# Depthwise convolution of a diffusion layer: split fp32r matmuls replaced by plain fp32 matmuls, tap matrices built ten groups ahead

**Profile.** The page is one execution under the profiler, slowest core; times in us unless marked ns, Lnnn a source line. Parts: engine busy times, 40 slices in busy tenths (PEclk is TensorE's granted clock), DMA queues, the critical chain, the costliest instruction groups (busy, mean ns, idle before and its releaser), DMA issues.

```text
span 1068.6 us, 14714 instructions
## 1 busy us (share of the span) xinstructions
PE 855.6 (80%) x4137; PEld 717.0 (67%) x4138; DVE 642.5 (60%) x772; ACT 402.7 (38%) x524; POOL 419.3 (39%) x384
## 2 busy tenths in 40 slices
PE   0259999899899557999923899999999999989700
PEld 0148888788789555888723688777877787777500
DVE  1885567677675695545457577747454345357448
ACT  2240211102000115444320687747454444457432
POOL 3263023323431684222212366626432433245436
PEclk9959899999898778999955899999999999999955
DMA  8806331332321021121572699989665655574183
GB/s 293 305 3 193 126 112 60 128 93 63 121 79 40 6 87 70 60 74 64 216 279 95 222 357 360 373 317 341 246 223 193 257 219 196 193 286 152 67 346 152
DMA packets 49371, 188.85 MB, mean 177 GB/s; under 512 B 15794, under 2 KB 15922, under 8 KB 32946
## 3 DMA queue, kind: packets, MB, share of 16 engines
q1 hardware_dynamic: 42418, 166.84, 42.9%
q0 software_dynamic: 6912, 21.50, 5.8%
HBM read 171.02 MB, written 20.45 MB: 179 GB/s over the span
## 4 chain that ended last, share of the span: by engine, by line
PE 66%; DVE 11%; issue 7%; POOL 6%; DMA 4%; ACT 3%; SPq 1%; POOLq 1%; ACTq 0%; DVEq 0%
PE ps L1784 5%; PE ps L1786 5%; PE ps L1785 5%; PE ps L1825 4%; PE ps L1980 4%; PE ps L2004 4%; PE ps L1981 3%; PE ps L1985 3%; PE ps L1982 3%; PE ps L1983 3%; PE ps L1984 3%; PE ps L2006 3%; PE ps L2005 3%; PE ps L1875 3%; PE ps L1877 3%
## 5 line engine op out<-in xcount | busy, mean ns | idle before, releaser
L1046 ACT ACTIVATE pr_hi<-raw_gu 128x1024 fp32r (+1 forms) x128 | 132.2, 1057 | 85.1 <-PE ps L1985 53.7
L1478 DVE TENSOR_TENSOR pr_lo<-raw_gu,pr_hi 128x1024 fp32r<-128x1024 f32 x96 | 115.5, 1244 | 64.3 <-ACT pr_hi L1046 63.9
L653 POOL TENSOR_TENSOR mx<-taps_hi,eye 128x640 fp32r<-128x640 f32 x64 | 89.9, 1426 | 121.4 <-PE ps L1827 121.3
L779 POOL TENSOR_TENSOR pr_lo<-raw_gu,pr_hi 128x1024 fp32r<-128x1024 f32 x32 | 78.6, 2457 | 138.0 <-ACT pr_hi L1046 131.3
L1825 PE MATMUL ps<-mx,ut_hi 128*128 128x256 f32 x320 | 92.3, 380 | 25.9 <-DVE ut_lo L1255 17.1
L1784 PE MATMUL ps<-wi_hi,sp_hi 128*128 128x512 f32 x256 | 103.6, 405 | 0.1
L1475 DVE TENSOR_TENSOR pr_lo<-raw_d,pr_hi 128x1024 fp32r<-128x1024 f32 x48 | 64.6, 1378 | 63.9 <-ACT pr_hi L1040 63.9
L1785 PE MATMUL ps<-wi_lo,sp_hi 128*128 128x512 f32 x256 | 101.4, 396 | 0.0
L1786 PE MATMUL ps<-wi_hi,sp_lo 128*128 128x512 f32 x256 | 101.3, 396 | 0.0
L946 ACT ACTIVATE pre<-pre 128x256 f32<-128x256 f32 x32 | 13.3, 417 | 211.5 <-DVE pre L1291 211.5
L1825 PEld LDWEIGHTS ps<-mx,ut_hi 128*128 128x128 f32 x320 | 71.8, 224 | 28.5 <-DVE ut_lo L1255 18.1
(11 more groups left out here) (239 smaller groups left out, 1948.3 us busy)
## 6 DMA issues: line engine op xcount, KB each, us to landing
raw_d<-in_w_down SPq DMA_DIRECT2D x32, 1024.0 KB, 6.9
raw_gu<-in_w_gate SPq DMA_DIRECT2D x32, 1024.0 KB, 5.7
raw_gu<-in_w_up SPq DMA_DIRECT2D x32, 1024.0 KB, 7.0
ada_stage<-in_w_ada SPq DMA_DIRECT2D x64, 256.0 KB, 2.7
stage<-in_w_in SPq DMA_DIRECT2D x8, 1024.0 KB, 5.8
y_all<-y_rows SPq DMA_DIRECT2D x8, 1024.0 KB, 12.1
ada_first<-in_w_ada SPq DMA_DIRECT2D x3, 2048.0 KB, 19.2
xv<-in_x SPq DMA_DIRECT2D x4, 1024.0 KB, 17.9
```

What stands on the lines that cost most here:

```text
L1046: act.activation(pr_hi[:, slot_, :].rearrange("p (g n) -> p g n", g=2), raw_gu[:, bass.ds(q, 1), :, k, :].rearrange("p o g n -> p (o g) n" ...
L1478: dve.tensor_tensor(pr_lo[:, slot_, :].rearrange("p (g n) -> p g n", g=2), raw_gu[:, bass.ds(q, 1), :, k, :].rearrange("p o g n -> p (o g) ...
```

**Timings so far.**

| | before |
|---|---|
| time, median of 3 runs | 1070.44 us |
| the profiled execution: its time / its span | 1070.35 us / 1068.6 us |
| TensorE busy | 855.6 us (80%), 4137 matmul records |
| VectorE busy | 642.5 us (60%), 772 |
| ScalarE busy | 402.7 us (38%), 524 |
| GpSimd busy | 419.3 us (39%), 384 |
| mean granted TensorE clock | 0.904 of full speed |

**Task.**

```python
def depthwise_conv(u, w, b):
    y = lax.conv_general_dilated(u, w[:, None, :], window_strides=(1,), padding='SAME',
                                 dimension_numbers=('NWC', 'WIO', 'NWC'),
                                 feature_group_count=u.shape[-1])
    return y + b

def conv_module(h, w_in, b_in, w_dw, b_dw, ln_g, ln_b, w_out, b_out):
    a, gt = jnp.split(h @ w_in + b_in, 2, axis=-1)
    u = a * jax.nn.sigmoid(gt)
    u = depthwise_conv(u, w_dw, b_dw)          # 31 taps
    u = jax.nn.silu(layernorm(u, ln_g, ln_b))
    return u @ w_out + b_out

y = conv_module(modulate(x, g_mix_pre, sh1, sc1), ...)
x = x + ga1 * rmsnorm(y, g_mix_post)
tokens = modulate(x, g_ffn_pre, sh2, sc2)
f = grouped_moe(tokens, ...)                   # 16 experts, two per token
x = x + ga2 * rmsnorm(f, g_ffn_post)
```

**Patch.** The convolution keeps u and the tap matrices in plain fp32: one matmul of 128 columns a tap block instead of a pair of 256 and 128 columns, one result part instead of two, no low parts. GpSimd alone builds the tap matrices, in ten slots instead of four that run on over the quarters. Taps and conv biases have two buffers each and are loaded by the sync queue, as is the projection's bias. One VectorE addition takes four groups out of PSUM in place of two additions for every two. The last quarter's moments are taken partly between these additions, VectorE makes all low parts of w_out, and the column matmuls (`columns`) move behind part of the convolution.

```diff
-QH = QG // CG
 ND = 5
 NM = ND * NT
 PAD = 2
-MSLOTS = 4
+MSLOTS = 10
 
...
-        mx = seq("mx", [P, MSLOTS, ND, 2, P], F32R)
+        mx = seq("mx", [P, MSLOTS, ND, P], F32)
         u = seq("u", [P, 2, QG, NT * GC], F32)
-        ut_hi = seq("ut_hi", [P, 2, BG, P + 2 * PAD], F32R)
-        ut_lo = seq("ut_lo", [P, 2, BG, P + 2 * PAD], F32R)
-        taps_raw = seq("taps_raw", [P, QG, NM], F32)
-        taps_hi = seq("taps_hi", [P, QG, NM], F32R)
-        taps_lo = seq("taps_lo", [P, QG, NM], F32R)
+        ut = seq("ut", [P, 2, BG, P + 2 * PAD], F32)
+        taps = seq("taps", [P, 2, QG, NM], F32)
         bin_row = seq("bin_row", [P, 2 * CQ], F32)
-        bdw_row = seq("bdw_row", [P, CQ], F32)
+        bdw_row = seq("bdw_row", [P, 2, CQ], F32)
         acc = seq("acc", [P, D], F32)
...
+            def load_bin(q):
+                if q > 0:
+                    sp.wait_ge(pre_done, NT * q)
+                sp.dma_start(bin_row[:, :], b_in[q:q + 1, :].partition_broadcast(P)).then_inc(brow_loaded, 16)
+
+            def load_bdw(q):
+                if q >= 2:
+                    sp.wait_ge(v_done, ONE + QB * (q - 1))
+                sp.dma_start(bdw_row[:, q % 2, :], b_dw[0:1, q * CQ:q * CQ + CQ].partition_broadcast(P)
+                             ).then_inc(bdw_loaded[q % 2], 16)
+
+            load_bin(0)
+            load_bdw(0)
+            load_bdw(1)
+            sp.wait_ge(const_made, 5)
             load_taps(0)
+            load_taps(1)
...
-                    if q > 0 and n == 4:
-                        sp.wait_ge(taps_split, 2 * q)
-                        load_taps(q)
+                    if q >= 2 and n == 4:
+                        load_bdw(q)
+                    if 1 <= q < NQ - 1 and n == 12:
+                        sp.wait_ge(m_done, QG * q)
+                        load_taps(q + 1)
                     load_ada(q, n)
+                if q < NQ - 1:
+                    load_bin(q + 1)
 
...
             def make_m(q, g):
 
-                if g < MSLOTS:
-                    pool.wait_ge(conv_done, ONE + QG * q)
-                else:
-                    pool.wait_ge(conv_done, QG * q + (ONE + g - MSLOTS + 1))
-                pool.tensor_tensor(mx[:, g % MSLOTS, :, 0, :].rearrange("p d (i c) -> p d i c", i=NT),
-                                   taps_hi[:, g, :].bitcast(F32).rearrange("p (d i) -> p d i", d=ND).unsqueeze(3)
+                n = QG * q + g
+                if g == 0:
+                    pool.wait_ge(taps_loaded[q % 2], 128 * (q // 2) + 128)
+                if n >= MSLOTS:
+                    pool.wait_ge(conv_done, ONE + n - MSLOTS + 1)
+                pool.tensor_tensor(mx[:, n % MSLOTS, :, :].rearrange("p d (i c) -> p d i c", i=NT),
+                                   taps[:, q % 2, g, :].rearrange("p (d i) -> p d i", d=ND).unsqueeze(3)
                                    .to_broadcast([P, ND, NT, GC]),
                                    eye16[:, :].unsqueeze(1).unsqueeze(1).to_broadcast([P, ND, NT, GC]),
-                                   ALU.mult).then_inc(mhi_done, 1)
-
-            def split_taps(q):
-                pool.wait_ge(taps_loaded, 128 * q + 128)
-                pool.wait_ge(mlo_done, ONE + QG * q)
-                pool.tensor_tensor(taps_hi[:, :, :], taps_raw[:, :, :], ones[:, 0:1].unsqueeze(1).to_broadcast([P, QG, NM]),
-                                   ALU.mult).then_inc(taps_split, 1)
-                pool.wait_ge(taps_split, 2 * q + 1)
-                pool.tensor_tensor(taps_lo[:, :, :], taps_raw[:, :, :], taps_hi[:, :, :].bitcast(F32),
-                                   ALU.subtract).then_inc(taps_split, 1)
-
-            def load_bin(q):
-                pool.wait_ge(pre_done, NT * q)
-                pool.dma_start(bin_row[:, :], b_in[q:q + 1, :].partition_broadcast(P)).then_inc(brow_loaded, 16)
-
-            def load_bdw(q):
-                pool.wait_ge(v_done, QH * q + ONE)
-                pool.dma_start(bdw_row[:, :], b_dw[0:1, q * CQ:q * CQ + CQ].partition_broadcast(P)).then_inc(bdw_loaded, 16)
-
+                                   ALU.mult).then_inc(m_done, 1)
...
+            pool.wait_ge(eye_made, NT)
             for q in range(NQ):
-                split_taps(q)
                 for g in range(QG):
-                    if q == 0 and g == MSLOTS:
-                        load_bin(1)
                     make_m(q, g)
-                if q + 2 < NQ:
-                    load_bin(q + 2)
-                if q + 1 < NQ:
-                    load_bdw(q + 1)
-
-
-
-            def split_wout(k):
-
-                pool.wait_ge(wo_hi_done, k + 1)
-                pool.tensor_tensor(sp_lo[:, k, :], stage[:, 1, 1024 * (k % 2):1024 * (k % 2) + 1024],
-                                   sp_hi[:, k, :].bitcast(F32), ALU.subtract).then_inc(wo_lo_done[1], 1)
...
-            def ut(q, b):
-
-                act.wait_ge(ut_tr, QB * q + (ONE + b + 1))
-                if b < 2:
-                    act.wait_ge(conv_done, ONE + QG * q)
-                else:
-                    act.wait_ge(conv_done, QG * q + (ONE + BG * (b - 1)))
-                act.activation(ut_hi[:, b % 2, :, PAD:PAD + P],
-                               ps[:, UT[b % 2], :].rearrange("p (g a) -> p g a", g=BG), ACT.Copy).then_inc(uthi_done, 1)
+            def turned(q, b):
+
+                n = QB * q + b
+                act.wait_ge(ut_tr, ONE + n + 1)
+                if n >= 2:
+                    act.wait_ge(conv_done, ONE + BG * (n - 1))
+                act.activation(ut[:, b % 2, :, PAD:PAD + P],
+                               ps[:, UT[b % 2], :].rearrange("p (g a) -> p g a", g=BG), ACT.Copy).then_inc(ut_done, 1)
...
-            ut(NQ - 1, 0)
-            ut(NQ - 1, 1)
             split_wout(0)
+            turned(NQ - 1, 0)
             split_wout(1)
-            ut(NQ - 1, 2)
+            turned(NQ - 1, 1)
             split_wout(2)
-            ut(NQ - 1, 3)
             split_wout(3)
+            turned(NQ - 1, 2)
             split_wout(4)
             split_wout(5)
+            turned(NQ - 1, 3)
+            split_wout(6)
+            split_wout(7)
...
-            def convolved(q, h):
-
-                vo = xv[:, :, q * CQ + CG * GC * h:q * CQ + CG * GC * (h + 1)].rearrange("p i (g c) -> p g i c", g=CG)
-                vp = ps[:, CV[h % 2], :].rearrange("p (g s i c) -> p g s i c", g=CG, s=2, i=NT)
-                dve.wait_ge(bdw_loaded, 16 * q + 16)
-                dve.wait_ge(conv_done, QG * q + (ONE + CG * (h + 1)))
-                dve.tensor_tensor(vo, vp[:, :, 1], bdw_row[:, CG * GC * h:CG * GC * (h + 1)]
-                                  .rearrange("p (g c) -> p g c", g=CG).unsqueeze(2)
-                                  .to_broadcast([P, CG, NT, GC]), ALU.add).then_inc(vb_done, 1)
-                dve.wait_ge(vb_done, QH * q + (h + 1))
-                dve.tensor_tensor(vo, vp[:, :, 0], vo, ALU.add).then_inc(v_done, 1)
+            def convolved(q, b):
+
+                n = QB * q + b
+                vo = xv[:, :, q * CQ + BG * GC * b:q * CQ + BG * GC * (b + 1)].rearrange("p i (g c) -> p g i c", g=BG)
+                dve.wait_ge(bdw_loaded[q % 2], 16 * (q // 2) + 16)
+                dve.wait_ge(conv_done, ONE + BG * (n + 1))
+                dve.tensor_tensor(vo, ps[:, CV[b % 2], :].rearrange("p (g i c) -> p g i c", g=BG, i=NT),
+                                  bdw_row[:, q % 2, BG * GC * b:BG * GC * (b + 1)]
+                                  .rearrange("p (g c) -> p g c", g=BG).unsqueeze(2)
+                                  .to_broadcast([P, BG, NT, GC]), ALU.add).then_inc(v_done, 1)
...
-                    if i == 0:
-                        ut(p, 0)
-                        ut(p, 1)
-                    else:
+                    if i > 0:
                         gate(q, i - 1)
                     if q == NQ - 1:
-                        dve.wait_ge(v_done, ONE + 2 * QH)
+                        dve.wait_ge(v_done, ONE + 2 * QB)
                         quarter_moments(i, 0)
                         quarter_moments(i, 1)
-                    if 0 < i < NT - 1:
-                        h = i - 1
-                        convolved(p, h)
-                        make_m(p, BG + CG * h)
-                        make_m(p, BG + CG * h + 1)
-                        if i in (2, 4):
-                            ut(p, i // 2 + 1)
+                    if i in (3, 5, 7):
+                        convolved(p, i // 2 - 1)
                 if q < NQ - 1:
                     split_lo(q + 1, 2)
                     split_lo(q + 1, 3)
-                convolved(p, QH - 2)
-                convolved(p, QH - 1)
                 gate(q, NT - 1)
+                convolved(p, QB - 1)
 
             p = NQ - 1
-            first_m(p)
-            ut(p, 0)
-            ut(p, 1)
             column(p)
             dve.wait_ge(modc_done, ONE + NQ)
             dve.tensor_tensor(vcol[:, 0, :], modc[:, 0, :], col[:, 2, :], ALU.mult).then_inc(vcol_done, 1)
```

(141 more changed lines are left out.)

1 line of the change is left out of this document (removed).

**Estimate beforehand.** TensorE was taken to bound the kernel in the quarters, while the last convolution waited on VectorE. Quarters 2 us, last quarter 24 us and fewer moments behind it 2 us sum to 28 us: 1042 us, range 1030 to 1058 us.

**After the run.** The edit saved 4.0% of the run time.

The kernel takes 1028.08 us (median of 4 runs, 1026.33 to 1030.02) against 1070.85 us of the kernel before beside it: a ratio of 0.960, 95% interval 0.958 to 0.962, or 42.8 us less. The forecast was 1042 us, range 1030 to 1058 us.

A forecast was written before the change was run, and what follows sets the result against it.

The forecast's parts named there:

- The last part: Last quarter's convolution: starts at about 350 us, ends about 374 us instead of 398.5, 24 us won; fewer moments behind, 2 us.
- The quarters together: 2 us won.: Quarters' convolutions: two waits of 3.4 us go, against matmuls costing 1.6 us more in each quarter; 2 us won.
- two stands of 3.4 us: Start of a quarter's convolution: TensorE's waits of 3.4 us for u's low part, two of which go.
- 1.6 us more of matmuls: Each quarter's convolution: 80 blocks at an estimated 0.25 us per plain fp32 matmul, against 0.23 us a pair.
- the overhead added for short ones: Convolution matmuls of 128 columns: estimate raised from 0.23 us to 0.25 us for the overhead of short matmuls.
- The strongest other side: Convolution: plain fp32 weights do not load behind short matmuls, 0.43 us a block, 1087 us; slower by over 0.2% given 0.10.

**Why the forecast was right in direction and too small.**

**The main cause.** The change took TensorE off a chain between two other engines, and off their pace. Before, GpSimd could begin a part's tap matrices only when the last result of the part before had been read, split the taps first, and then built beside VectorE, which built the low parts and wrote u's low part; TensorE's first convolution matmul came behind all of that, and in the last part its later ones waited for VectorE's matrices too. With this work put back on both engines and the new matmuls kept, the kernel took 1054.27 us against 1028.08 us: 26.2 of the 42.8 us. With the old order of the column matmuls and the last gating put back too it took 1062.09 us (1059.22 to 1064.72), another 7.8 us. Neither half does it alone to that extent: GpSimd with four slots, a later start and two more operations cost 9.2 us, VectorE's work in the last part 12.6 us, VectorE's work at the head of the quarters nothing (1027.88 us). In the last part the two together cost 24.5 us to the first matmul with w_out (71.6 against 47.1 us), a little more than the sum of the two, 21.5 us.

Most of it is pace and not the head: 6.4 of these 24.5 us lie ahead of the convolution's first matmul, 18.1 us between it and the last result read. The windows of that convolution, before the change, after it, and with both engines' work put back (from and to us, length, then busy time and count of TensorE, its weight loads, VectorE, ScalarE, GpSimd; granted clock of TensorE; DMA share, GB/s):

```profile
362.20:398.10 35.90, 27.02 (x168) 25.91 (x168) 30.15 (x35) 5.10 (x6) 28.07 (x16) 0.79 0.14 51
```

```profile
335.60:356.20 20.60, 20.55 (x170) 20.36 (x168) 19.42 (x22) 7.58 (x9) 14.02 (x8) 0.92 0.29 103
```

```profile
345.40:384.00 38.60, 25.41 (x168) 24.34 (x168) 35.86 (x38) 5.09 (x6) 26.72 (x15) 0.82 0.16 55
```

TensorE is busy for all of it only after the change. The run with both engines' work put back is 2.8 us longer here than the kernel before, as VectorE carries the change's moments and low parts of w_out besides; so the 26.2 us are not an exact share.

**The last part.** That it would start earlier and run shorter was right. The forecast had a start 12 us earlier, a convolution of 24 us in place of 36 us, and 2 us behind it: 26 us. Read: 13.8 us between the last projection matmul and the convolution, 20.6 us of convolution in place of 35.9 us, 2.4 us behind it, 31.5 us in all. Part of the early start is the order: the first batch of u is turned already between the last groups of the part before. With the old order put back, on top of both engines' work, the convolution started 5.2 us later after the last projection matmul (21.8 against 16.6 us).

**The step that failed: "The quarters together: 2 us won."** They gave 12.8 us by the end of the last projection. The forecast set two stands of 3.4 us that go against 1.6 us more of matmuls in each of three quarters. The term was mis-sized in three places. First and most, a plain fp32 matmul was put at 0.25 us and 1.6 us a quarter was charged for it; it takes 0.22 us a block, less than the pair's 0.23 us. Against a gain of 0.6 us that is 2.2 us a quarter, 6.5 us for the three (an estimate from these block times). With the pair back alone the first matmul with w_out came only 1.6 us later, so this is a small gain and not a cost. The estimate's own basis, a quarter of a matmul of 512 columns, gave 0.23 us; the overhead added for short ones isn't in the trace. Second, only the stand of 3.4 us was counted, not the clock behind it. The windows of the kernel before show it at the head of the fourth quarter's convolution (columns as in the windows above):

```profile
286.00:289.40 3.40, 0.02 (x1) 0.00 (x0) 2.43 (x6) 1.39 (x3) 0.00 (x0) 1.00 0.45 143
289.40:292.40 3.00, 3.00 (x15) 3.00 (x15) 3.00 (x6) 0.00 (x0) 0.64 (x1) 0.53 0.51 74
```

After the stand the granted clock is 0.53 for 3 us, close to the lower level of 1.2 GHz, and the first two groups take 3.93 us (289.40 to 293.33) in place of the 2.25 us of two groups at full clock: 1.7 us more in each full quarter. Stand, clock and cheaper blocks (80 times 0.007 us) are 3.5 (from start to start), 1.7 and 0.6 us, 5.8 us a quarter, where 5.7 and 5.3 us were read. Third, 1.6 us came before any convolution: the first quarter's projection ended at 121.34 in place of 122.95 us, in all seven profiles with the change's loads on the sync queue (120.9 to 121.3 us). TensorE's first long wait, for VectorE's sum of the first loads, is 41.6 us after the change in place of 43.8 us. That is seen, not tested. The three make 11.5 us, where the term missed 10.8 us.

**The strongest other side.** It had plain fp32 weights not loading behind such short matmuls, 0.43 us a block and 1087 us. (Its own terms, 48 us of TensorE work against 26 us, give 1092 us.) It did not happen: a block took 0.22 us, and the weight load of the plain matmuls has a median of 192 ns, that of the projection's fp32r matmuls 188 ns. The Trainium skill, in "TensorE: Matmul & The Clock Gate", section "Weight-path perf modes — Fast Weight Load (FWL) and DoubleRow", says that fast weight load, a faster way to load a matmul's weights, is off for FP32; the block time of 0.22 us shows no price of it at this shape.

**What was given back.** Behind w_out the kernel takes 654.0 us in place of 651.7 us. 2.1 us of that is one wait of TensorE for a low part of w_down (6.8 in place of 4.7 us). The kernels that come late to this point have 651.9 and 652.2 us, those that come early 653.8 to 655.5 us; why wasn't tested.

**Still open.** With both engines' work and the order put back, 9.3 us to the kernel before are left (1062.09 against 1071.38 us). The two profiled executions are 6.2 us apart. Of that 2.1 us lie at the start, 0.3, 0.5 and 2.6 us in the three parts beside a projection and 1.3 us in the last part, and behind w_out the kernel before is 0.5 us shorter. The last part's 1.3 us hide more: ahead of its convolution the kernel before takes 2.1 us more and behind it 2.4 us more, in it 3.3 us less. The single reading of PSUM, the matmuls and the smaller loads share the rest, and were not told apart. That GpSimd builds ten matrices ahead rather than four was not timed by itself.

**What to carry to other kernels.**

A stand of TensorE at the head of a stage is priced by the whole chain that ends it and by the clock behind it, not by the operation that releases it: putting back VectorE's work at the head of the quarters, which the wait names, alone, cost nothing here. Where the operands of a later stage depend only on weights, build them ahead across the stage's border, with double-buffered inputs, and keep the second builder off; in the last part the two builders together cost 24.5 us. Look beyond the stand at the head to the pace of the builders behind it: the last convolution, with no projection beside it to hide them, became 15.3 us shorter, and its start came 13.8 us earlier.

**What the runs showed of the hardware.**

A plain fp32 matmul of 128x128 by 128 columns takes 0.22 us from start to start at full clock (20 records of ten matmuls in 2.14 to 2.23 us), where an fp32r pair of 256 and 128 columns takes 0.23 us.

GpSimd and VectorE slow each other on these products of 128x640: VectorE's four took 3.83 us alone and 6.28 us beside GpSimd's, and GpSimd's four 5.23 us alone and 7.38 us together. The Trainium skill, "SBUF — State Buffer", section "SBUF: two separate sides", says that the two share a port pair, which one operation holds as an exclusive lock, and that this holds where VectorE's operation has two inputs in SBUF and GpSimd's reads SBUF, as here. If the four and four took turns for their whole length, they would need 9.1 us (an estimate, 3.83 and 5.23 us one after the other). They took 7.4 us, so they slowed each other and still overlapped in part.

TensorE's granted clock fell to 0.50 (1.2 GHz) behind a stand of 2.27 us in one kernel and stayed at 1.00 (2.4 GHz) behind one of 2.21 us in another, at the head of the same quarter's convolution. TensorE had been busy without a gap in the 4.7 us ahead of the stand in both.
